# A mixture-of-experts decoder layer: expert weight rows in 16 KB pieces, a bf16 combination, a tail taken tile by tile

## The edit

Expert weights: `(p k)` takes the place of `(k p)` in the reads of w1 and w2, so that a partition of a unit holds two successive rows of w1 (2 x 8 KB) or four of w2 (4 x 4 KB), 16 KB in one piece; the same bytes are read in all. The order of the selected rows' columns and of the activations' columns follows it, by strided writes of two copies that exist already; the norm's gain is read in a second order, `g2_by_k`.

```diff
-                    return t["moe_w1"][0, e, u * 256:(u + 1) * 256, :].rearrange("(k p) n -> p k n", p=P)
-                return t["moe_w2"][0, e, (u - 4) * 512:(u - 3) * 512, :].rearrange("(k p) n -> p k n", p=P)
+                    return t["moe_w1"][0, e, u * 256:(u + 1) * 256, :].rearrange("(p k) n -> p k n", p=P)
+                return t["moe_w2"][0, e, (u - 4) * 512:(u - 3) * 512, :].rearrange("(p k) n -> p k n", p=P)
...
-            w1 = t["moe_w1"][0].rearrange("e (u k p) n -> (e u) p k n", u=4, p=P)
-            w2 = t["moe_w2"][0].rearrange("e (u k p) n -> (e u) p k n", u=2, p=P)
+            w1 = t["moe_w1"][0].rearrange("e (u p k) n -> (e u) p k n", u=4, p=P)
+            w2 = t["moe_w2"][0].rearrange("e (u p k) n -> (e u) p k n", u=2, p=P)
...
                 act.wait_ge(sem("sel_done"), value)
-                ACTF(xsel, ps[:, TURN_B, :], ACT.Copy).then_inc(sem("xsel_ready"), 1)
+                ACTF(xsel_by_m, ps[:, TURN_B, :].rearrange("s (h m k) -> s h m k", h=2, k=2), ACT.Copy).then_inc(sem("xsel_ready"), 1)
...
                 dve.wait_ge(sem("xT_done"), value)
                 TT(xselT.rearrange("p (g j) s -> p g j s", g=2), ps[:, TURN_B, :].rearrange("p (j g s) -> p g j s", j=4, g=2),
-                   g2.rearrange("p (g j a) -> p g j a", g=2, a=1).broadcast_to([P, 2, 4, SLOTS]), ALU.mult).then_inc(sem("xselT_ready"), 1)
...
-                TT(a_sb, u_sb, s_sb, ALU.mult).then_inc(sem("act_ready"), 1)
+                TT(a_by_m, u_sb.rearrange("s (m k) -> s m k", k=4), s_sb.rearrange("s (m k) -> s m k", k=4), ALU.mult).then_inc(sem("act_ready"), 1)
```

```diff
             def combine(ready):
 
-                pe.wait_ge(sem("ysb_ready"), ready)
-                pe.wait_ge(sem("pgT_ready"), ready)
+                pe.wait_ge(sem("ysb_ready"), ready * 4)
                 for tt in range(2):
+                    for part in y_parts:
+                        for g in range(2):
+                            mm(ps[:, 2 * tt + g, :], PgT[64 * g:64 * g + 64, P * tt:P * tt + P], part[64 * g:64 * g + 64, :], False, True)
+                for part in y_parts:
                     for g in range(2):
-                        mm(ps[:, 2 * tt + g, :], PgT[64 * g:64 * g + 64, P * tt:P * tt + P], y_sb[64 * g:64 * g + 64, :], False, True)
-                for g in range(2):
-                    m = mm(ps[64 * g:64 * g + 64, 4, :], PgT[64 * g:64 * g + 64, 2 * P:TOK], y_sb[64 * g:64 * g + 64, :], False, True)
+                        m = mm(ps[64 * g:64 * g + 64, 4, :], PgT[64 * g:64 * g + 64, 2 * P:TOK], part[64 * g:64 * g + 64, :], False, True)
                 m.then_inc(sem("comb_done"), 1)
+
+            def turn_gates(b):
+
+                pe.wait_ge(sem("xsel_ready"), b + 2)
+                pe.wait_ge(sem("pg_ready"), b + 1)
+                for tt, (t0, tn) in enumerate(TILES):
...
                         if u == 0 and part == 1:
-                            pe.wait_ge(sem("ysb_ready"), b + 1)
+                            pe.wait_ge(sem("ysb_ready"), b * 4 + 2)
                         for kk in range(2):
                             k = 2 * u + kk
...
                 following = None
                 for u in range(4, 6):
@@ -1060,17 +1079,11 @@
                             m = mm(ps[64 * g:64 * g + 64, UP_B, :], actT[:, k % 4, 64 * (k // 4):64 * (k // 4) + 64],
                                    w[:, kk, 512 * g:512 * g + 512], k == 0, False)
                     m.then_inc(used[s], 1)
-                    if u == 5:
+                    if u == 4:
+                        pe.wait_ge(sem("pgT_ready"), b + 2)
+                        turn_rows(b + 2)
+                    else:
                         following = next_expert()
-                for g in range(2):
-                    c0 = 2048 + 512 * g
-                    m = mm(ps[64 * g:64 * g + 64, UP_B, :], Ebc[0:96, :], b12s[0:96, c0:c0 + 512], False, True)
-                m.then_inc(sem("y_done"), 1)
-                pe.wait_ge(sem("xselT_ready"), b + 2)
-                pe.wait_ge(sem("pg_ready"), b + 1)
-                for tt, (t0, tn) in enumerate(TILES):
-                    m = pe.transpose(ps[:, TURN_B, t0:t0 + tn], Pg[0:tn, tt, :], ident[0:tn, 0:tn])
-                m.then_inc(sem("pgT_done"), 1)
                 return following
 
...
+            pe.wait_ge(sem("ple_in"), 64)
+            for tt in range(2):
+                for g in range(2):
+                    mm(ps[:, 2 * tt + g, :], gmT[0:NE, P * tt:P * tt + P], b2[0:NE, 512 * g:512 * g + 512], False, True)
+            for g in range(2):
+                mm(ps[64 * g:64 * g + 64, 4, :], gmT[0:NE, 2 * P:TOK], b2[0:NE, 512 * g:512 * g + 512], False, True)
             combine(nb + 1)
...
                 act.wait_ge(sem("actT_done"), b + 1)
                 ACTF(actT.rearrange("p j c -> p (j c)"), ps[:, GATE_B, :], ACT.Copy).then_inc(sem("actT_ready"), 1)
-                act.wait_ge(sem("y_done"), b + 1)
-                ACTF(y_sb, ps[:, UP_B, :], ACT.Copy).then_inc(sem("ysb_ready"), 1)
-                act.wait_ge(sem("pgT_done"), b + 2)
-                ACTF(PgT, ps[:, TURN_B, 0:TOK], ACT.Copy).then_inc(sem("pgT_ready"), 1)
-
-
+                act.wait_ge(used[uslot[5]], b + 1)
+                act.wait_ge(sem("pgT_ready"), b + 2)
+                ACTF(y_parts[0], ps[:, UP_B, :], ACT.Copy, scale=gate_col).then_inc(sem("ysb_ready"), 1)
+                act.wait_ge(sem("ysb_ready"), b * 4 + 6)
+                ACTF(y_parts[1], y_rest, ACT.Copy).then_inc(sem("ysb_ready"), 1)
...
+                TT(a_by_m, u_sb.rearrange("s (m k) -> s m k", k=4), s_sb.rearrange("s (m k) -> s m k", k=4), ALU.mult).then_inc(sem("act_ready"), 1)
+                dve.wait_ge(sem("pgT_done"), b + 2)
+                dve.tensor_reduce(gate_col, ps[:, TURN_B, 0:TOK], AX.X, ALU.add).then_inc(sem("gate_col_ready"), 1)
+                TS(PgT, ps[:, TURN_B, 0:TOK], 0.0, None, ALU.is_gt).then_inc(sem("pgT_ready"), 1)
                 rows_turned(b + 2)
+                dve.wait_ge(sem("gate_col_ready"), b + 1)
+                dve.wait_ge(sem("ysb_ready"), b * 4 + 5)
+                STT(y_rest, ps[:, UP_B, :], gate_col, y_parts[0], ALU.mult, ALU.subtract).then_inc(sem("ysb_ready"), 1)
+                dve.wait_ge(sem("ysb_ready"), b * 4 + 7)
+                TT(y_parts[2], y_rest, y_parts[1], ALU.subtract).then_inc(sem("ysb_ready"), 1)
             dve.wait_ge(sem("comb_done"), nb + 1)
```

```diff
+            def gate_logits(n, ks=range(KD)):
+                m = products(n, LOGIT_BANKS[n], h3T, lambda k, g: slots[uslot[g]][:, k, :], ks, KD - 1)
+                if ks[-1] == KD - 1:
+                    m.then_inc(sem("logits_done"), 1)
...
+            def turn_h3(tt):
+
+                tn = TILES[tt][1]
+                banks = H3_BANKS[tt]
+                per = KD // len(banks)
+                for k in range(KD):
+                    m = pe.transpose(ps[:, banks[k // per], tn * (k % per):tn * (k % per) + tn], h2[0:tn, tt, k * P:(k + 1) * P], ident[0:tn, 0:tn])
+                    if k % per == per - 1:
+                        m.then_inc(sem("hT_done"), 1)
...
+            pe.wait_ge(sem("pT_ready"), 2)
+            ple_product(4)
+            pe.wait_ge(sem("xn_ready"), 7)
+            turn_h3(2)
+            ple_product(0)
             for half in range(2):
                 pe.wait_ge(landed[uslot[half]], 16 * (before[uslot[half]] + NE + 1))
-            for n in range(5):
-                if n >= 2:
-                    pe.wait_ge(sem("ple_sig_ready"), n - 1)
-                ple_products(n, GATE_BANKS[n % 2], h3T, lambda k, g: slots[uslot[g]][:, k, :], KD).then_inc(sem("ple_done"), 1)
+            pe.wait_ge(sem("hT_odd_ready"), KD + 2)
+            gate_logits(4, range(KD // 2))
+            pe.wait_ge(sem("x_summed"), 3)
+            pe.wait_ge(sem("xn_ready"), 8)
+            turn_h3(0)
+            gate_logits(4, range(KD // 2, KD))
+            ple_product(1)
+            pe.wait_ge(sem("hT_odd_ready"), KD + 4)
+            gate_logits(0)
+            pe.wait_ge(sem("ple_added"), 1)
+            pe.wait_ge(sem("xn_ready"), 9)
+            turn_h3(1)
+            ple_product(2)
+            ple_product(3)
+            gate_logits(1)
+            pe.wait_ge(sem("hT_odd_ready"), KD + 6)
+            pe.wait_ge(sem("ple_added"), 2)
+            gate_logits(2)
+            pe.wait_ge(sem("ple_added"), 3)
+            gate_logits(3)
 
...
+            for i, n in enumerate(TAIL_ORDER):
+                act.wait_ge(sem("logits_done"), 2 + i + 1)
+                if i >= 2:
+                    act.wait_ge(sem("ple_added"), i - 1)
+                ACTF([g_sb, u_sb][i % 2], ps[:, LOGIT_BANKS[n], :], ACT.Sigmoid).then_inc(sem("ple_sig_ready"), 1)
...
+                    ACTF(warm, eps_col, ACT.Sqrt)
+                    act.wait_ge(sem("ple_added"), i + 1)
+                    rms(n // 2, h2[:, n // 2, :])
...
+                t0, tn = TILES[tt]
+                banks = H3_BANKS[tt]
```

(109 more changed lines are left out.)

9 lines of the change are left out of this document (5 added, 4 removed).

## The program it belongs to

```python
def moe_ffn(h, ...):                        # h: 320 x 1024, 32 experts, top 4
    logits = h @ router_w + router_b
    top_vals, top_idx = lax.top_k(logits, TOP_K)
    gates = jax.nn.softmax(top_vals, axis=-1)
...
    def expert_block(args):
        xe, e = args
        hid = xe @ w1[e] + b1[e]            # 1024 x 2048 weights, 8 MB
        gate = jnp.minimum(hid[:, :D_EXPERT], SWIGLU_LIMIT)
        up = jnp.clip(hid[:, D_EXPERT:], -SWIGLU_LIMIT, SWIGLU_LIMIT)
        act = gate * jax.nn.sigmoid(SWIGLU_ALPHA * gate) * (up + 1.0)
        return act @ w2[e] + b2[e]          # 1024 x 1024 weights, 4 MB
...
x = x + moe_ffn(h2, ...)
h3 = rmsnorm(x, norm3_g)
x = x + jax.nn.sigmoid(h3 @ ple_gate_w) * (p @ ple_w)
y = rmsnorm(x, final_norm_g)
```

## The kernel as it stood

| | |
|---|---|
| median of 3 runs | 1666.4 us |
| lowest, highest | 1664.62, 1666.56 us |
| profiled execution, its own time | 1667.13 us |
| its span | 1665.3 us |
| PE busy | 1606.9 us (96%) |
| DVE, ACT, POOL busy | 442.3, 316.9, 111.6 us |
| chain that ended last | PE 71%, DMA 21%, DVE 3%, ACT 2% |
| DMA | 477.36 MB in 112369 packets, mean 287 GB/s |
| issues of expert weights | 192 of 2048 KB |
| one pass of the loop with TensorE not waiting (1562.26 to 1590.70 us on the chain that ended last) | 28.44 us |

### Its profile

How to read it: one execution, slowest core, us unless ns; L and a number is a source line. 1 busy time by engine, 2 the same in 40 slices (tenths; PEclk the granted TensorE clock), 3 DMA queues, 4 the chain that set the end, 5 groups by cost and what they waited for, 6 DMA issues and landing times.

```text
span 1665.3 us, 20980 instructions
## 1 busy us (share of the span) xinstructions
PE 1606.9 (96%) x8487; PEld 748.4 (45%) x8488; DVE 442.3 (27%) x966; ACT 316.9 (19%) x529; POOL 111.6 (7%) x150
## 2 busy tenths in 40 slices
PE   7999999999999999999999999999999999999997
PEld 4767776776575433333333333333333333333332
DVE  3665322224751412121211111111121111112122
ACT  2224221122400221111111111111011111111123
POOL 1321201011105020000000000000000000000000
PEclk9999999999999899999999999999999999999999
DMA  4334212125766489987999999999999979949940
GB/s 161 108 118 137 102 52 96 57 94 173 220 179 240 180 330 420 416 346 311 420 417 418 419 416 419 417 417 419 417 418 419 416 303 366 419 195 409 415 158 32
DMA packets 112369, 477.36 MB, mean 287 GB/s; under 512 B 7387, under 2 KB 18068, under 8 KB 79476
## 3 DMA queue, kind: packets, MB, share of 16 engines
q1 hardware_dynamic: 109846, 467.64, 70.8%
q0 software_dynamic: 2480, 9.11, 1.9%
HBM read 469.72 MB, written 6.62 MB: 286 GB/s over the span
## 4 chain that ended last, share of the span: by engine, by line
PE 71%; DMA 21%; DVE 3%; ACT 2%; issue 1%; POOL 1%; SPq 0%; POOLq 0%; DVEq 0%; ACTq 0%
PE ps L632 68%; DMA arena<-in_moe_w 20%; PE ps L982 1%; ACT arena L1345 1%; PE ps L1072 1%; POOL arena L624 1%; DVE arena L1563 1%; PE ps L650 0%; DMA arena<-in_state_conv 0%; DVE arena L1597 0%; DVE arena L1480 0%; DVE arena L1560 0%; ACT arena L1230 0%; DVE arena L1601 0%; PE ps L1125 0%
## 5 line engine op out<-in xcount | busy, mean ns | idle before, releaser
L632 PE MATMUL ps<-arena 128*64 128x512 f32 (+12 forms) x7898 | 1517.3, 475 | 31.3 <-DMA arena<-in_moe_w 17.2
L632 PEld LDWEIGHTS ps<-arena 128*64 128x64 f32 (+6 forms) x7898 | 684.6, 148 | 833.6 <-issue 661.9
L1812 DVE TENSOR_SCALAR arena<-ps 128x512 f32<-128x512 f32 x35 | 24.2, 692 | 446.5 <-PE ps L632 446.5
L1360 ACT ACTIVATE arena<-arena 128x512 f32<-128x512 f32 x35 | 22.0, 630 | 475.7 <-DVE arena L1812 475.7
L1805 DVE COPY arena<-arena 96x64 bf16 x35 | 6.7, 191 | 253.9 <-PE ps L1072 248.3
L1365 ACT ACTIVATE arena<-ps 128x512 f32<-128x512 f32 x35 | 20.9, 597 | 261.6 <-PE ps L632 261.6
L1784 DVE TENSOR_TENSOR arena<-ps,arena 128x512 f32<-128x512 f32 x36 | 24.9, 692 | 126.6 <-PE ps L982 126.6
L1345 ACT ACTIVATE arena<-ps 128x512 f32<-128x512 f32 x36 | 21.5, 598 | 136.7 <-PE ps L632 136.7
L1360 ACT ACT_TABLE_LOAD x35 | 44.9, 1283 | 0.6
L1447 DVE SCALAR_TENSOR_TENSOR arena<-arena 128x344 f32<-128x344 f32 x48 | 35.5, 740 | 1.7
L1228 ACT ACTIVATE arena<-ps 128x320 f32<-128x320 f32 x32 | 13.9, 435 | 97.9 <-PE ps L632 97.8
(11 more groups left out here) (249 smaller groups left out, 630.2 us busy)
## 6 DMA issues: line engine op xcount, KB each, us to landing
arena<-in_moe_w SPq DMA_DIRECT2D x192, 2048.0 KB, 19.9
arena<-in_w_in SPq DMA_DIRECT2D x16, 2048.0 KB, 11.1
arena<-in_state_delta POOLq DMA_DIRECT2D x16, 512.0 KB, 6.3
arena<-in_w_proj_a SPq DMA_DIRECT2D x2, 2048.0 KB, 11.3
out_sd_s<-arena SPq DMA_DIRECT2D x8, 512.0 KB, 5.7
arena<-in_w_proj_b SPq DMA_DIRECT2D x2, 2048.0 KB, 11.5
arena<-in_w_out SPq DMA_DIRECT2D x2, 2048.0 KB, 7.9
arena<-in_ple_gate_w SPq DMA_DIRECT2D x2, 2048.0 KB, 16.0
```

Source lines behind the costliest of these rows:

```text
L632: return pe.matmul(out, lhsT, rhs, start=first, stop=last, skip_group_check=True)
L1360: ACTF(s_sb, g_sb, ACT.Sigmoid, scale=ALPHA).then_inc(sem("glu_sig_ready"), 1)
L1812: TS(g_sb, ps[:, GATE_B, :], LIMIT, None, ALU.min).then_inc(sem("glu_gate_ready"), 1)
```

## A guess before measuring

The prediction took the weight stream and TensorE to bound the expert stage in turn. It summed 1666 - 17 (layout) - 9 (combination) - 1 (tail) to about 1639 us, with 1629 to 1656 us 8 times in 10.

## Timing with the edit

Run time went down by 1.0%.

The kernel after takes 1650.22 us (median, 1648.96 to 1653.7), against 1666.48 us for the kernel before in the same comparison. The ratio is 0.9897, 95% interval 0.9881 to 0.9913: about 16 us less. The profiled execution has a span of 1649.3 us, 16.0 us less than before.

The account below looks back on a forecast made before the run.

Parts of the forecast that it names:

- The stream: Expert weights from the stall at about 750 us: 16 KB pieces give about 430 GB/s, 29.2 us per expert, about 17 us saved.
- The passes bound by TensorE: Before the stall and after 1350 us: bf16 combination, without the bias pair, saves about 0.6 us a pass, 9 us over 15.
- The evictions: Between expert blocks: the new evictions of 0.6 and 0.7 us should hide behind the first four matmuls of the next w1.
- The tail: After the loop: about 1 us gained; six float32 bias matmuls come in, table load and the copies at the end go.
- strongest rival: Expert loop: 16 KB pieces no faster, output-bank chain costs TensorE a further microsecond per pass it bounds; about 1675 us; slower 0.04.

## Review

### Why the prediction was nearly right

The forecast was 1639 us with a range to 1656; measured were 1650 us. The direction and the two main mechanisms held, the gain was 16 us in place of 27, and the tail lost time where a gain was forecast.

The main cause of the 16 us is the loop over the 35 expert blocks, which became 21.9 us shorter (988.84 to 966.92 us from the first pass to the last). A pass is bound by the stream where TensorE waits for an expert's weights, and by TensorE elsewhere. Two things do it together: weights in pieces of 16 KB stream at 428 GB/s in place of 418, so that a pass bound by the stream takes 29.37 us in place of 30.11; and the bf16 combination shortens a pass bound by TensorE from 28.45 us to 27.95 us. With the layout alone the loop was 8.8 us shorter and the kernel took 0.9951 of the time before; with the combination and the new tail alone the loop was 9.0 us shorter, but the kernel gained nothing (1.0008, interval 0.9997 to 1.0019), as its tail grew by 10.6 us. Together the loop gains more than the sum of both, since each part alone leaves the other bound standing: with the layout alone TensorE bounds all passes, at 28.83 us with the strided copies, with the combination alone it waits 34.9 us for weights, twice as long as before.

Step by step:

- **The stream.** The forecast took two windows with rates of 421 and 404 GB/s for pieces of 8 and 4 KB, read a fixed cost per piece from them, and expected 430 GB/s and 17 us. The rate is 428 GB/s, and over the 20 passes from the last stall to the next expert with two blocks the kernel is 14.9 us shorter (590.6 to 575.8 us). The mechanism is right: with the layout alone the stream showed the same 428 GB/s. Its size was a little high. The forecast read 12 ns per piece and engine; the passes give about 9 ns, an estimate from 0.74 us less per expert and 80 pieces less on each of 16 engines (128 to 48). "DMA: Bandwidth & Descriptors" of the Trainium skill (section "Where 436 GB/s comes from") puts the ceiling of the ports at 435 GB/s; the 428 GB/s measured here lie just below it. If that ceiling holds here, larger pieces would have little left to win, which no run tried.
- **The passes bound by TensorE.** Expected were 0.6 us in each of 15, 9 us; measured are 0.50 us in the 14 that lie outside that stretch, 7 us. That came near only because two misses offset each other. The combination gave more than expected: with the copy of the selected rows in plain order such a pass took 27.57 us, 0.88 us less than before, of which 0.74 us lie in TensorE's stretch of selection and combination (4.96 to 4.22 us). And the forecast put the strided copy of the selected rows, which the new layout needs, at nothing. Its write in permuted order takes 1.06 us in place of 0.60, TensorE waits 0.56 us for it in every pass, and the pass is 0.38 us longer by it. With this copy alone written in plain order the loop was 5.3 us shorter.
- **The evictions.** The forecast had the reads of the expert output from PSUM hide behind the first four matmuls of the next expert's w1, which they do: TensorE waits for none of them in the loop, and from the first read of the output to VectorE's clamp of the next w1 result the kernel takes 14.24 us (1551.51 to 1565.75), and before 14.90 us with 0.64 us of the gates' transposes in it.
- **The tail.** This step failed. The forecast was a gain of 1 us; it is a loss of 4.1 us. Up to the end of the last combination the kernel is 8.3 us slower (17.6 to 25.9 us from the clamp of the last pass), and behind it, where the tiles now follow one another, 4.2 us faster (61.9 to 57.6 us). The forecast took the six new matmuls for the output bias to lie "partly inside a wait" and did not ask when their load lands, nor what they cost. TensorE, which now waits for all small loads ahead of the bias matmuls instead of behind the last combination, stands still for 2.2 us until the final norm's gain has landed, which it does not read, and then runs bias matmuls and combination at a granted clock of 0.50 for most of 10.1 us. With that wait taken away by another order of the loads, what follows the clamp of the last pass took 79.7 us in one trace, in place of 83.6 and 85.2, and about as long as before (79.5); bias matmuls and combination still met the lower clock, and took 8.4 us. With the bias matmuls left out as well, TensorE paused 3.0 us, the combination ended 2.5 us earlier, the clock stood at 0.50 for longer, and the stretch took 81.3 us. What makes the clock fall there stays open. The end of the chain did get shorter, from 7.5 to 5.1 us behind the last logits.
- **The start.** The expert stage starts 1.9 us later in the trace of the kernel after. With the same first stage its first clamp lay at 596.9 us in one execution and at 599.8 us in another, so this need not come from the change. The granted clock fell between 140 and 150 us in all six traces of kernels with the new combination, and in neither of the two traces without it; why is not shown.

In numbers: -14.9 - 7.0 + 4.1 + 1.9 = -15.9 us, against -17 - 9 - 1 forecast. The tail is the largest miss, 5.1 us; the stream and the passes bound by TensorE miss 2 us each, the start 1.9 us. The price that the forecast put on its strongest rival, 1675 us, does not come out of its own terms: no gain from the pieces and a microsecond more in 15 passes give 1666 - 9 - 1 + 15 = 1671 us. Neither happened.

### What to carry to other kernels

Where a stream and an engine bound a loop in turn, shortening one of them alone moves the loop onto the other; count how many passes each bounds, with a mark that runs once a pass, before adding gains. A layout that gives a DMA larger pieces can have its price in a permuted write, as here; time that write against the work that hid the plain one (here 0.66 us of transposes, enough for 0.60 us and not for 1.06). When a wait moves forward, look at every load that it covers: here the last of them, for the final norm, landed 2.2 us after TensorE was ready, and TensorE never reads it.

### What the runs showed of the hardware

- A ScalarE copy of 128x512 float32 from PSUM takes 0.60 us when it writes in order and 1.06 us when successive elements land 128 words apart; VectorE's product of the same shape takes 0.69 us in order and 1.06 us with the same spacing. "SBUF — State Buffer" of the Trainium skill (section "Door 1: The DMA port swizzle") says that SBUF works in lines of 16 bytes and that accesses which change the line each time pay for it. Both writes here agree with it.
- Pieces of 16 KB moved 428 GB/s, a mix of 8 and 4 KB 418 GB/s, at a DMA share of 1.01 and 1.02: the engines were as busy, and moved 2.4% more.
- The granted clock fell to 0.50 (1.2 GHz) in the tail after a pause of TensorE of 2.2 us (kernel after), after one of 3.0 us (no bias matmuls), and after none (loads reordered), where the float32 bias matmuls, whose weights have only 32 rows, ran without a gap ahead of it. In the kernel before, with a pause of 0.62 us, a float32 combination and no bias matmuls, it stayed full. In the loop, with the bf16 combination in every pass, it was 1.00.
